# A state-space scan whose decay rows are spread over the partitions by TensorE instead of by DMA

### Which function is being tuned?

```python
def ssd_scan(xh, dt, a, bmat, cmat):
    xc = (xh.astype(jnp.float32) * dt[..., None]).reshape(b, nc, L, G, R, P)
    ...
    a_cs = jnp.cumsum((dt * a).reshape(b, nc, L, G, R), axis=2)
    causal = jnp.tril(jnp.ones((L, L), dtype=bool))
    seg = a_cs[:, :, :, None] - a_cs[:, :, None, :]
    decay = jnp.exp(jnp.where(causal[None, None, :, :, None, None], seg, -jnp.inf))
    cb = jnp.einsum('bclgn,bcsgn->bclsg', cc, bc)
    y_diag = jnp.einsum('bclsgr,bcsgrp->bclgrp', cb[..., None] * decay, xc)
    decay_to_end = jnp.exp(a_cs[:, :, -1:] - a_cs)
    chunk_states = jnp.einsum('bclgn,bclgrp->bcgrpn', bc, xc * decay_to_end[..., None])
    chunk_decay = jnp.exp(a_cs[:, :, -1])
    # scan: state = state * chunk_decay + chunk_states; prev is the state before each chunk
    ...
    y_off = jnp.einsum('bclgn,bcgrpn->bclgrp', cc, prev) * jnp.exp(a_cs)[..., None]
    return (y_diag + y_off).reshape(b, s, G, R, P)
```

### What was edited?

The store of `acs_row` to DRAM and the sixteen broadcast reads are removed. A constant `sel` of 12 x 1536 is loaded once at the start of the stage; its block h (12 x 128) has ones in row h and zeros elsewhere. For each chunk TensorE multiplies each of the 12 blocks by the chunk's 12 x 128 columns of `acs_row`, which puts row h on all 128 partitions, in the PSUM tile `bc` (128 x 1536, one buffer of three banks). VectorE's `min` and `dte_arg` and ScalarE's `exp_bc` read `bc` in PSUM. `dte_arg` now comes after `min`, and `exp_bc` after a wait for `dte_arg` of its own chunk. The matmuls of `y` are issued head by head, where before the two heads of a pair alternated. SyncE's zero fill of `y_scratch` no longer stands behind the broadcasts.

```diff
@@ mixer_in, SyncE
-                    st.wait(e, st.act, "acs_row")
-                    e.dma_start(self.acs_dram.rearrange("c h t -> h c t"),
-                                self.acs_row.rearrange("h (c t) -> h c t", t=CH)).then_inc(s_acs, 16)
-                    e.wait_ge(s_acs, 16)
@@ ssd
+            sel = st.sb("sel", [HEADS, HEADS * P])
+            bc = st.ps("bc", [P, 3 * HALF])
@@ ssd, SyncE
-                    for c in range(NCH):
-                        row = self.acs_dram[c].rearrange("h t -> (h t)").unsqueeze(0).to_broadcast([P, HEADS * CH])
-                        if c >= 2:
-                            wait(e, "y", c - 2)
-                        e.dma_start(m[c % 2], row).then_inc(s_bm[c % 2], 16)
-                        e.dma_start(ce[c % 2], row).then_inc(s_bc[c % 2], 16)
-                        if c == 1:
-                            self.clear_sems(e)
+                    e.dma_start(sel[:, :], ins["sel"]).then_inc(s_sel, 16)
+                    self.clear_sems(e)
@@ ssd, TensorE
                     def decays(c, b):
+                        wait(e, "dte_arg", c - 1)
+                        wait(e, "exp_bc", c - 1)
+                        for h in range(HEADS):
+                            k = e.matmul(bc[:, h * CH:(h + 1) * CH], sel[:, h * P:(h + 1) * P],
+                                         self.acs_row[:, cols(c)], start=True, stop=True)
+                        done(k, "bc")
                         wait(e, "b_staged", c)
                         wait(e, "cbm", c - 1)
...
-                        for h in range(0, HEADS, 2):
-                            o = [xy[HD * j:HD * (j + 1), (h // 2) * CH:(h // 2 + 1) * CH] for j in range(2)]
-                            for w, x, first in ((xdt, m[b], True), (state, ce[b], False)):
-                                for j in range(2):
-                                    k = e.matmul(o[j], w[:, (h + j) * HD:(h + j + 1) * HD], x[:, (h + j) * CH:(h + j + 1) * CH],
-                                                 start=first, stop=not first)
+                        for h in range(HEADS):
+                            o = xy[64 * (h % 2):64 * (h % 2) + 64, (h // 2) * CH:(h // 2 + 1) * CH]
+                            e.matmul(o, xdt[:, h * HD:(h + 1) * HD], m[b][:, h * CH:(h + 1) * CH], start=True, stop=False)
+                            k = e.matmul(o, state[:, h * HD:(h + 1) * HD], ce[b][:, h * CH:(h + 1) * CH], start=False, stop=True)
...
+                    e.wait_ge(s_sel, 16)
                     turn_x(0)
@@ ssd, ScalarE
-                        spread(e, s_bc, c, b)
-                        e.nop(nofuse=True)
-                        done(e.activation(ce[b], ce[b], ACT.Exp), "exp_bc")
                         wait(e, "dte_arg", c)
-                        e.nop(nofuse=True)
+                        done(e.activation(ce[b], bc[:, :], ACT.Exp), "exp_bc")
                         done(e.activation(dte[:, b, :], dte[:, b, :], ACT.Exp), "dte")
@@ ssd, VectorE
-                        spread(e, s_bm, c, b)
-                        wait(e, "xdte", c - 2)
-                        done(e.tensor_tensor(dte[:, b, :], heads(m[b], CH)[:, :, CH - 1], chunk(self.acs_tok, c), ALU.subtract), "dte_arg")
-                        wait(e, "dte_arg", c)
-                        done(e.tensor_tensor(heads(m[b], CH), heads(m[b], CH), per_head(chunk(self.acs_tok, c), CH), ALU.min), "min")
+                        wait(e, "bc", c)
+                        wait(e, "y", c - 2)
+
+                        done(e.tensor_tensor(heads(m[b], CH), heads(bc[:, :], CH), per_head(chunk(self.acs_tok, c), CH), ALU.min), "min")
+                        done(e.tensor_tensor(dte[:, b, :], heads(bc[:, :], CH)[:, :, CH - 1], chunk(self.acs_tok, c), ALU.subtract), "dte_arg")
@@ layout
+    sel = np.zeros((HEADS, HEADS, P), f)
+    sel[np.arange(HEADS), np.arange(HEADS)] = 1
```

More of the change, by code:

```diff
@@ L281, in build @@
             self.xt_dram = nc.dram_tensor("xt_scratch", (P, KT, T), F32).ap()
-            self.acs_dram = nc.dram_tensor("acs_scratch", (NCH, HEADS, CH), F32).ap()
             self.h_dram = nc.dram_tensor("h_scratch", (T, D), F32).ap()
@@ L525, in mixer_in @@
             wa = [self.x[:, SSD_T, :], self.x[:, SSD_T + 1, :], wa_own[:, :]]
-            s_wp, s_c, s_acs = st.sem("wp"), st.sem("c"), st.sem("acs")
+            s_wp, s_c = st.sem("wp"), st.sem("c")
             s_wa = [st.sem(f"wa{b}") for b in range(3)]
@@ L753, in ssd @@
             cb = st.ps("cb", [P, HALF])
-            s_fill, s_zeros, s_state0 = (st.sem(n) for n in ("fill", "zeros", "state0"))
-            s_bm, s_bc = [st.sem(f"bcast_m{b}") for b in range(2)], [st.sem(f"bcast_ce{b}") for b in range(2)]
-            spread = lambda e, sems, c, b: e.wait_ge(sems[b], 16 * (c // 2) + 16 if isinstance(c, int) else 8 * c + (16 - 8 * b))
+            bc = st.ps("bc", [P, 3 * HALF])
+            s_sel, s_fill, s_zeros, s_state0 = (st.sem(n) for n in ("sel", "fill", "zeros", "state0"))
             zeros = self.x[:, SSD_T + 1, 0:HALF]
@@ L764, in ssd @@
             new_states = sb_[:, :].rearrange("p (b x) -> p b x", x=HALF)[:, :, 0:2 * W_]
-            steps = Steps(st, 4, {"pe": ("x_turned", "b_turned", "cb", "y", "states"),
+            steps = Steps(st, 4, {"pe": ("x_turned", "b_turned", "cb", "bc", "y", "states"),
                                   "act": ("btok", "exp_bc", "dte", "cdec", "exp_seg", "y_out"),
@@ L2421, in layout @@
     return {
-        "cols": cols, "consts": consts, "member": member,
+        "cols": cols, "consts": consts, "sel": sel.reshape(HEADS, -1), "member": member,
         "member_t": np.ascontiguousarray(member.transpose(2, 1, 0)),
```

### What does the profiler show before the change?

The page is one execution under the profiler, slowest core; times in us unless marked ns, Lnnn a source line. Parts: engine busy times, 40 slices in busy tenths (PEclk is TensorE's granted clock), DMA queues, the critical chain, the costliest instruction groups (busy, mean ns, idle before and its releaser), DMA issues. The chain is left out here.

```text
span 2568.5 us, 44002 instructions
## 1 busy us (share of the span) xinstructions
PE 2206.2 (86%) x15736; PEld 1645.4 (64%) x15736; DVE 1322.7 (51%) x1615; ACT 802.4 (31%) x1108; POOL 621.2 (24%) x444
## 2 busy tenths in 40 slices
PE   2699966679556888898959898999999999999998
PEld 1588856358422444454537776767888888888887
DVE  7677179722444678786855527763423113311244
ACT  3211133210234577786753004551100000000013
POOL 0133325222000000000013452322333333333333
PEclk6799987779687899998977998999999999999999
DMA  6333213231899996999943220001111111111113
GB/s 253 145 122 122 92 57 116 90 134 58 346 410 407 360 347 220 404 334 333 339 188 123 74 70 1 0 4 62 49 49 49 50 49 49 44 47 49 49 58 115
DMA packets 106173, 376.75 MB, mean 147 GB/s; under 512 B 8224, under 2 KB 19200, under 8 KB 105732
## 3 DMA queue, kind: packets, MB, share of 16 engines
q1 hardware_dynamic: 87636, 332.99, 35.8%
q10 hardware_dynamic: 13008, 23.07, 2.4%
q0 software_dynamic: 5472, 19.93, 2.2%
HBM read 344.45 MB, written 31.51 MB: 146 GB/s over the span
## 5 line engine op out<-in xcount | busy, mean ns | idle before, releaser
L1497 PE MATMUL moe_hu<-x_res,moe_xt 128*32 128x256 f32 x5120 | 337.1, 407 | 79.9 <-DVE moe_xt L1413 53.2
L1391 DVE COPY x_res<-moew_raw 128x2048 f32 x243 | 270.3, 1136 | 189.4 <-DMA moew_raw<-in_w 113.1
L1497 PEld LDWEIGHTS moe_hu<-x_res,moe_xt 128*32 128x32 f32 x5120 | 163.2, 116 | 210.3 <-issue 88.9
L239 PE MATMUL ff_acc<-ff_yh,ff_w_hi 128*128 128x512 f32 x704 | 274.4, 390 | 0.0
L239 PE MATMUL ff_acc<-ff_yl,ff_w_hi 128*128 128x512 f32 x704 | 273.9, 389 | 0.0
L239 PE MATMUL ff_acc<-ff_yh,ff_w_lo 128*128 128x512 f32 x704 | 273.9, 389 | 0.0
L1391 ACT ACTIVATE x_res<-moew_raw 128x2048 f32 (+1 forms) x121 | 197.2, 1630 | 106.4 <-DMA moew_raw<-in_w 63.5
L207 POOL CAST ff_w_hi<-ff_w_raw 128x1024 fp32r<-128x1024 f32 (+1 forms) x82 | 81.9, 999 | 545.5 <-PE ff_acc L239 545.5
L239 PE MATMUL ff_acc<-xh,ff_w_hi 128*128 128x512 f32 x480 | 188.2, 392 | 7.8 <-DVE ff_w_lo L223 7.1
L239 PE MATMUL in_acc<-xh_mix,in_w_hi 128*128 128x512 f32 x368 | 144.5, 393 | 55.3 <-DVE in_w_lo L223 55.3
L209 POOL TENSOR_TENSOR ff_w_lo<-ff_w_raw,ff_w_hi 128x1024 fp32r<-128x1024 f32 (+1 forms) x82 | 188.7, 2301 | 6.6
(11 more groups left out here) (352 smaller groups left out, 3874.3 us busy)
## 6 DMA issues: line engine op xcount, KB each, us to landing
moew_raw<-in_w SPq DMA_DIRECT2D x192, 1024.0 KB, 19.2
ff_w_raw<-in_w_up SPq DMA_DIRECT2D x44, 512.0 KB, 3.3
mid_w_raw<-in_w_qkv SPq DMA_DIRECT2D x24, 512.0 KB, 3.3
in_w_raw<-in_w_in SPq DMA_DIRECT2D x23, 512.0 KB, 3.3
x_res<-in_w_ada SPq DMA_DIRECT2D x20, 512.0 KB, 4.8
y_scratch<-acc_sq ACTq DMA_DIRECT2D x80, 128.0 KB
prep_wa<-in_w_ada SPq DMA_DIRECT2D x18, 512.0 KB, 5.9
ff_w_raw<-in_w_down SPq DMA_DIRECT2D x16, 512.0 KB, 3.3
```

The source lines that it names most:

```text
L239: m = pe.matmul(o, w[:, b, k * P:(k + 1) * P], x[:, k, h:h + HALF], start=(k == 0 and t == 0), stop=(k == kt - 1 and t == 2))
L1391: m = e.activation(to, src, ACT.Copy) if k == "act" else e.tensor_copy(to, src)
L1497: m = e.matmul(hu[u % 2][rows(j), 0:2 * FW].rearrange("p (a f) -> p a f", a=2), xt[:, t, rows(u)], w[:, :, FW * j:FW * (j + 1)], start=(t ...
```

### How long did it take before?

| | before |
|---|---|
| time, median of 3 runs | 2567.19 us (2566.33 to 2570.34) |
| profiled execution: its time, its span | 2570.34 us, 2568.5 us |
| mean granted TensorE clock | 0.908 |
| TensorE matmul busy | 2206.2 us (86%) |
| VectorE busy | 1322.7 us (51%) |
| ScalarE busy | 802.4 us (31%) |
| GpSimd busy | 621.2 us (24%) |
| DMA moved | 376.75 MB, mean 147 GB/s |

### What was predicted before the run?

VectorE was taken to bound the scan; 3.7 + 1.3 - 2.9 = 2.1 us a chunk, 15 us over seven, plus about 4 us first chunk and 1 us end: plus 20 us, 2587 us, range 2575 to 2599 us.

### Faster or slower?

Change in run time: +1.1%.

| | before | after |
|---|---|---|
| time, median | 2566.99 us (4 runs, 2566.33 to 2570.34) | 2594.64 us (4 runs, 2593.3 to 2597.12) |
| span of the profiled execution | 2568.5 us | 2597.6 us |
| mean granted TensorE clock | 0.908 | 0.902 |

The ratio after to before is 1.0106 (95% interval 1.0089 to 1.0124): the changed kernel is slower by 27.7 us, as forecast, with a size of 1.4 times the forecast 20 us.

What follows compares the result with a forecast made beforehand.

Steps and rivals of the forecast that it cites:

- That VectorE bounds the scan, and that the removed DMAs give back nothing: Scan chunk: VectorE busy 12.37 of 13 us; broadcasts run a chunk ahead, so removing them by itself gains nothing.
- `min` starts 3.7 us later in a chunk: Between `state` and `min`: twelve spreading matmuls, estimated at 3.4 us with a rising clock, delay `min` some 3.7 us per chunk.
- `ce` waits 1.3 us for the later exponential: After `cbm`: `exp_bc` (1.48 us) runs behind `min` and `dte_arg`, so `ce` waits about 1.3 us more per chunk.
- `ce` gets back 2.9 us from GpSimd: Four `ce` fall from 5.83 to about 3 us as `seg` mostly moves into VectorE's wait: minus 2.9 us per chunk.
- The first chunk costs 4 us, the end 1 us: First chunk waits about 4 us for `sel` and the spreading; the slower order of `y` adds 1 us at the end.
- The other side, with full clock, a spreading of 2.6 us, and 2562 us in all: Strongest counter-case: TensorE at full clock, spreading 2.6 us, `ce` 2.2 us, chunk no longer than before, about 2562 us.

### Why was the prediction right in direction and 8 us too small?

The changed kernel took 2594.64 us against 2566.99 us, 27.7 us more. I had forecast 2587 us, 20 us more, with a range up to 2599 us.

**The main cause.** The twelve selector matmuls that spread the decay rows stand, in each chunk, between VectorE's `state` of one chunk and its `min` of the next, on the ring that VectorE and TensorE form. VectorE waits about 6 us for them in most chunks, and the chunk takes 17.4 us instead of 13.4 us. With these matmuls alone issued one pass of the loop earlier, ahead of the turning of B, and everything else of the change kept, the kernel took 2566.15 us, 0.9987 times the kernel before beside it (0.9975 to 0.9998; 2570.32 us): the loss was gone. It was gone in sum: the first chunk still came 6.2 us later, and the six steps between chunks behind it, at 12.4 us in the mean, were together 6.4 us shorter than before.

**That VectorE bounds the scan, and that the removed DMAs give back nothing.** Right as far as the traces show. VectorE was busy 12.37 of 13 us before, and of its and ScalarE's waits only one at the start of the stage, of 2.0 us, had ended with a broadcast. Nor did the traffic itself lengthen a chunk: before, the chunk took 13.4 us both at a DMA share of 0.31 (418 to 431 us) and, beside the zero fill, at 0.71 (457 to 470 us).

**`min` starts 3.7 us later in a chunk.** Here lies the step that failed. The spreading was put at 3.4 us, on the estimate that TensorE's clock would rise on the way; the pace read from the trace had given 5.4 us. It takes 5.48 us in most chunks, and `min` starts 5.9 us later. The granted clock in a 5.4 us window of the spreading was 0.50, the 1.2 GHz level, and it still was through `cb` and the first 3.9 us of `y`, after TensorE had been without a gap of note for over 11 us. In the one chunk with a shorter spreading (4.22 us) the clock was high at first and fell on the way, from 0.85 in the first 2 us to 0.50 in the rest, with TensorE busy throughout. The mis-sized term is worth 2.2 us in most chunks. With the selector padded to 128 rows the clock was at 1.00, the 2.4 GHz level, right behind the spreading, but inside it most chunks saw little of the rise: 4.4 to 5.2 us. So two things were wrong in one estimate. With the 12-row matmuls the clock did not rise during the spreading, and even 128-row ones, begun after TensorE's wait of 2.8 us for `state`, did not reach 3.4 us in these chunks.

The Trainium skill (TensorE: Matmul & The Clock Gate, section "Part 1: The HAM clock gate") has an idle engine at 1.2 GHz and a busy one at 2.4 GHz, and has activity release the throttle. The trace agrees on the two levels (0.50 and 1.00), and with the padded spreading also on the rise (1.00 behind it). With the 12-row spreading the measurement decides: the engine was busy for 5.4 us in it and 5.9 us more behind it, and the clock stayed at 0.50.

**`ce` waits 1.3 us for the later exponential.** Right in kind, with 1.0 us more between `min` and `ce`; `ce` waits 1.16 us for the exponential's chain, where it had waited for nothing before.

**`ce` gets back 2.9 us from GpSimd.** Right in kind, 2.6 us in size: 3.25 us for four instead of 5.83 us. A chunk is then 5.9 + 1.0 - 2.6 us, less another 0.35 us between `ce` and `state`, which gives 4.0 us where 2.1 us was forecast. The six steps between the first and the seventh `state` add 21.6 us in all, where I counted seven of 2.1 us, 15 us.

**The first chunk costs 4 us, the end 1 us.** The first `state` came 6.2 us later; here too the spreading took 5.49 us at the low clock, and TensorE began 1.4 us later, behind the load of `sel`. The end cost nothing (0.15 us less), and with the order of `y` put back the kernel took 2595.39 us, 1.0108 times the kernel before, against 1.0106: the term that I had given 1 us was none.

The sum is then 21.6 + 6.2 - 0.15 = 27.6 us. From `state` to `min` the six steps took 44.9 us in all, against 11.6 us before: 33.3 us more, where six times 3.7 us is 22.2 us. So the mis-sized spreading alone is worth some 11 us there and 2 us in the first chunk, more than the forecast lacked. The step counted too many, the 0.35 us and the end made it smaller again, which is luck as far as the nearness of the forecast goes.

**The other side, with full clock, a spreading of 2.6 us, and 2562 us in all.** This needed the clock to be high where the matmuls stood, and it was low. With the spreading issued one pass earlier, behind the turning of x, it took about 3 us in four of six chunks, and these chunks took 11.8 us, shorter than the 13.4 us of before. So a gain like the one that this scenario imagined exists, but the place of the matmuls in TensorE's order barred it.

### What carries over to other kernels?

When a DMA that ran ahead is replaced by work on an engine, look first at where in that engine's order the work lands: here, behind an operand of the last chunk, it was paid in full, and one pass of the loop ahead it was nearly free. When the trace holds a pace for the same stretch of the chunk, price the new work by that pace, and take a rise of the clock as the case to be shown and not as the likely one. An improvement can hide under the loss: here VectorE and GpSimd collided less, which only showed in the time once the wait was gone.

### What did the runs show of the hardware?

In the changed kernel TensorE's granted clock was 0.50 through 5.4 us of matmuls that used 12 of 128 rows, and 0.50 for at least 5.9 us more of 128-row `cb` and `y` matmuls behind them. The same products padded to 128 rows were followed by 1.00 at once. Issued one pass earlier, after some 6 us with a mean clock of 0.81 to 0.97, the 12-row spreading took about 3 us in four chunks (clock 0.91 to 1.00) and 5.49 us in two (clock 0.50); with 128 rows it took 2.84 us in four. What decides between the two kinds of chunk is not shown.

GpSimd's `xdte` runs beside VectorE's `min` in the kernel before and in the kernel with the spreading moved. The tile view of the kernel before, then the timeline of the other:

```profile
L819 POOL TENSOR_TENSOR ssd_xdte<-ssd_xdt,ssd_dte x6: 3062/3067/3069, 390.1 to 457.3; 128x768 f32<-128x768 f32 x6
```

```profile
433.79 1.76 DVE L925 TENSOR_TENSOR ssd_m<-ssd_bc,acs_tok 128x1536 f32<-128x1536 f32 x1
433.81 1.47 POOL L808 TENSOR_TENSOR ssd_xdte<-ssd_xdt,ssd_dte 128x768 f32<-128x768 f32 x1 [5.95 <-issue]
```

It took 3.07 us where `min` had two operands in SBUF, and 1.47 us where one of the two came from PSUM. `min` took 1.76 us either way, and the DMA share beside the longer `xdte` was 0.00 (417.0 to 420.1 us and 430.4 to 433.5 us), so the broadcasts were not in its way. The Trainium skill (GPSIMD Engine Reference, section "8. Key points") names contention of GpSimd with VectorE instructions that have two SBUF inputs, and the trace agrees with 3.07 against 1.47 us. This is how the kernel with the spreading moved reaches chunks of 11.8 us: GpSimd is done with `xdte` when `min` ends, `seg` starts 0.5 to 0.7 us behind `min`, after a copy, and has run 1.3 to 1.5 of its 2.75 us when the first `ce` starts, while before it ran for all of its 3.06 us beside `ce` (3.68 us for four `ce`, against 5.83 us). It is read from the traces, and no run changed the source of `min` by itself.
